# Routed experts in plain float32 on 32-column strips of the array, ring slots freed in two parts, attention scores issued earlier

## The chip, the cores and the metric

One core of a Trainium2 chip runs the kernel. The metric is the device time of one execution in microseconds, from start to end of the program. Before the change three runs took 1322.79, 1325.60 and 1331.21 us (median 1325.6).

The engines of the core work from queues of their own and meet at semaphores: PE (TensorE, with PEld for its weight loads), DVE (VectorE), ACT (ScalarE), POOL (GpSimd) and SP (SyncE), which here only issues DMAs.

## What is computed

One encoder layer over 512 tokens of width 1024, all in float32. The part around the change is the mixture of experts at its end (64 experts of hidden width 256, each token goes to 8 of them):

```python
def moe_ffn(xn, ...):
    scores = sigmoid(xf @ w_router)                  # 512 x 64; top 8 of 4 of 8 groups, weights scaled
    shared = (silu(xf @ ws_gate) * (xf @ ws_up)) @ ws_down
    ...
    def step(acc, inp):                              # one block of tokens of expert e
        xb = xf[tok]
        hb = silu(xb @ we_gate[e]) * (xb @ we_up[e])
        yb = hb @ we_down[e]
        return acc.at[tok].add(wb[:, None] * yb), None
```

Ahead of it stand two attention mixers on one input projection: A (dilated windows with 129 keys, three groups) and B (8 query heads on 2 key heads, all 512 keys), gated, projected and added.

## The kernel before, in words

Every engine's program is written out by hand, in its own order; a `Fori` loop of three experts a round repeats it for the middle experts. The stages are: norm and input projection (0 to 190 us), attention (190 to 320), gates, branch and output projection (320 to 500), router and shared expert (to about 560), the 64 routed experts, and the copy of the result.

**Attention.** 24 units of two heads for 128 queries, in the order A, B, B, B, A, B for each of four query blocks. PE computes the scores of a unit into two of four PSUM banks (an A unit in two parts, near and strided keys), DVE takes the maximum (and adds masks for A), ACT the exponential, DVE scales, PE turns the probabilities (`turn_probs`, L1580), ACT copies them, and PE multiplies with the values (`weigh`, L1597; two heads on two 64-column halves of the array). In the loop at L1608 PE issues, ahead of `turn_probs(n)`, scores up to a fixed distance: two units' parts beyond `n`.

**Routed experts.** For expert n POOL gathers up to 96 rows (`CAP`) from DRAM, PE turns them (L1496), DVE scales them into `xgT`. `gate_up` (L1687) is 8 matmuls, k = 0 to 7: the gathered rows, 96 columns, are the stationary operand, and 256 gate and 256 up weights stream by into one bank. In float32 each such matmul is two records of PE in the trace. ACT applies silu, DVE multiplies, PE turns the hidden rows (L1695). The down product (L1783 to L1789) is split: the weights (`down_high`, `down_low`) and the hidden rows (`hidden_high`, `hidden_low`) are parted by ACT, DVE and POOL into a high part in fp32r and the rest, and PE adds three products of one record each. The last expert alone takes the plain float32 `down`. ACT scales the 96 by 1024 rows (L801), and POOL adds them to the rows in DRAM by an indirect DMA (L1439), one at a time.

PE's turn for expert n: turn the gathered rows of n+1, turn the hidden rows of n-1, gate_up of n, the index product of n+4 (`place`, L1712), down of n-1.

**The ring.** Weights lie in three slots of 3 MB: gate, up, down. SP loads all three parts of expert n (L592) once the down product of n-3, the slot's last user, is done. One semaphore a slot counts the parts; PE and ACT wait for all of them.

Of the kernel before, what the change touches and what calls it, by code (L numbers as in the profile page):

```python
# [45 lines left out]
CAP = 96  # L46
FEWER = (64, 80)
# [110 lines left out]
def build(nc, a, out, xn2_rows, sum_rows):  # L158
    ctx = ExitStack()
    with ctx:  # L160
# [11 lines left out]
        with ExitStack() as under:  # L172
# [7 lines left out]
            down_high_t, down_low_t = (at(n, 2 * D) for n in ("down_high", "down_low"))  # L180
# [16 lines left out]
        hid_high_t, hid_low_t = sb("hidden_high", 2 * P, F32R), sb("hidden_low", 2 * P, F32R)  # L197
# [22 lines left out]
        branch_high, branch_low = view(down_high_t, 0, 4, HALF), view(down_low_t, 0, 4, HALF)  # L220
# [48 lines left out]
        down_high, down_low = view(down_high_t, 0, 2, D), view(down_low_t, 0, 2, D)  # L269
        hid_high, hid_low = view(hid_high_t, 0, 2, P), view(hid_low_t, 0, 2, P)  # L270
# [76 lines left out]
        ring_loaded = [sem(f"ring_loaded{i}") for i in range(NSLOT)]  # L347
# [58 lines left out]
        down_high_ready = sem("down_high_ready")  # L406
        down_low_dve = sem("down_low_ready_dve")
        down_low_pool = sem("down_low_ready_pool")
        hid_high_ready = sem("hidden_high_ready")
# [83 lines left out]
        def split_down_low(eng, waiter, ex, c, done):  # L493

            waiter.wait_ge(down_high_ready, ex.n + 1)
            _, w = ffn_parts(expert_slot(ex))
            low_of(eng, down_low[:, c, :], w[:, c, :], down_high[:, c, :]).then_inc(done, 1)


        per_slot = [3 * 16 if L_SHARED % NSLOT == i else 0 for i in range(NSLOT)]  # L500

        def wait_load(eng, n):
            eng.wait_ge(ring_loaded[n % NSLOT], per_slot[n % NSLOT])
# [4 lines left out]
        def wait_expert(eng, ex):  # L508
            s = expert_slot(ex)
            eng.wait_ge(ring_loaded[s], per_slot[s] + 48 * (ex.third + 1))  # L510

        EXPERTS_IN_0 = sum((L_EXPERT + e) % NSLOT == 0 for e in range(E))
# [34 lines left out]
        def _(sp):  # L547
# [43 lines left out]
            def load(n, dst, src):  # L591
                sp.dma_start(dst, src).then_inc(ring_loaded[n % NSLOT], 16)  # L592

            def load_ffn(n, gate, up, down):
                w = slot(n)
                load(n, w[:, 0:K * FF], gate.rearrange("(p k) f -> p (k f)", k=K))
                load(n, w[:, K * FF:2 * K * FF], up.rearrange("(p k) f -> p (k f)", k=K))
                load(n, w[:, 2 * K * FF:], down.rearrange("(p c) d -> p (c d)", c=2))
# [3 lines left out]
            load_ffn(L_SHARED, a["ws_gate"][0], a["ws_up"][0], a["ws_down"][0])  # L602
# [6 lines left out]
            def load_expert(ex, free_sem, free_at):  # L609
                if free_sem is not None:  # L610
                    sp.wait_ge(free_sem, free_at)
                n = ex.n
                load_ffn(L_EXPERT + ex.c, pick(a["we_gate"][0], n), pick(a["we_up"][0], n),
                         pick(a["we_down"][0], n))
# [8 lines left out]
            load_expert(Expert(0), out_done, 2 * T)  # L623
            store_xn2(T - 1)
            load_expert(Expert(1), out_done, 2 * T)
# [11 lines left out]
            load_expert(Expert(2), down_done, T)  # L637
            store_stream(3)
            load_expert(Expert(3), down_done, T + 1)
            with sp.Fori(0, LOOPS) as i:  # L640
                for j in range(3):
                    ex = Expert(LOOP0 + j, i)
                    load_expert(ex, down_done, ex.n + (T - 2))
            for c in range(LAST0, E):
                load_expert(Expert(c), down_done, c + T - 2)

            def further(j, e):
                sp.wait_ge(down_done, j + (E + T))
                w = ring[:, 0:SLOT]
                for i, name in enumerate(("we_gate", "we_up")):  # L650
                    sp.dma_start(w[:, i * K * FF:(i + 1) * K * FF],
                                 pick(a[name][0], e).rearrange("(p k) f -> p (k f)", k=K)
                                 ).then_inc(ring_loaded[0], 16)
                sp.dma_start(w[:, 2 * K * FF:], pick(a["we_down"][0], e).rearrange("(p c) d -> p (c d)", c=2)
                             ).then_inc(ring_loaded[0], 16)
# [12 lines left out]
        def _(act_e):  # L668
# [126 lines left out]

            def scale_rows(ex):
# [4 lines left out]
                nc.scalar.activation(y_s[ex.buf][0:CAP], bank2(4)[0:CAP], ACT.Copy,  # L801
                                     scale=w_b[0:CAP, ex.buf:ex.buf + 1]).then_inc(y_scaled, 1)
# [13 lines left out]
            def split_down_high(ex):  # L816


                wait_expert(act_e, ex)
                if isinstance(ex.n, int) and ex.n == 0:  # L820
                    act_e.wait_ge(gu_done, T)
                else:
                    act_e.wait_ge(down_done, ex.n + T)
                _, w = ffn_parts(expert_slot(ex))
                high_of(nc.scalar, down_high, w).then_inc(down_high_ready, 1)

            silu(T)
            split_down_high(Expert(0))
            for c in range(1, LOOP0):
                silu(T + c)  # L830
                scale_rows(Expert(c - 1))
                if c < E - 1:
                    split_down_high(Expert(c))
            with act_e.Fori(0, LOOPS) as i:
                for j in range(3):
                    ex = Expert(LOOP0 + j, i)
                    silu(ex.n + T)
                    scale_rows(ex.next(-1))
                    split_down_high(ex)
            for c in range(LAST0, E):  # L840
                silu(T + c)
                scale_rows(Expert(c - 1))
                if c < E - 1:
                    split_down_high(Expert(c))
# [1013 lines left out]
```

## Time and profile before

| | |
|---|---|
| median of three runs | 1325.6 us |
| the profiled execution | 1324.68 us |
| its span | 1322.8 us |
| mean granted clock of PE | 0.97 |
| busy: PE, DVE, ACT, POOL | 1206.6, 577.2, 409.4, 502.0 us |
| DMA traffic | 279.52 MB, mean 211 GB/s |

Busy time of PE counts overlapping matmuls once, so a PE that is busy all the time can still be below its rate. The DMA share is the mean over 16 DMA engines. A record is one instruction in the trace. "a <- b" in a row of waits reads: a waited for b.

### The profile page before, as it was taken

Reading aid. Unit: us, or ns where it says so; the run is one execution under the profiler, and the core shown is the slowest. Engines: PE = TensorE matmul, PEld = TensorE weight load, DVE = VectorE, ACT = ScalarE, POOL = GpSimd, SP = SyncE. Lnnn points to the kernel's source line nnn. Section 1 sums busy time; section 2 is a strip of 40 time slices with the busy share of each in tenths; the row PEclk is TensorE's granted clock in tenths of the full one; section 3 lists DMA queues with packets and bytes.
Section 4 is the critical chain, followed back from the end, with each engine's and each line's share of the span. In section 5 each row is a group of like instructions: output and inputs, shape, how many; then the busy total and the mean of one; then the engine's idle time right before and its main releaser. Section 6 shows DMA issues by size and latency. Waiting matters only on the chain.

```text
span 1322.8 us, 16791 instructions
## 1 busy us (share of the span) xinstructions
PE 1206.6 (91%) x5168; PEld 744.9 (56%) x5169; DVE 577.2 (44%) x1330; ACT 409.4 (31%) x591; POOL 502.0 (38%) x438
## 2 busy tenths in 40 slices
PE   5998877778999999999999999999999899999993
PEld 4776655556888785454554555555545454555541
DVE  6768776663333344543333333333333333333320
ACT  4334335553222332022222222222222222222220
POOL 5435321000232210153555445555555545554542
PEclk9999988998999999998998999999999999999997
DMA  5311220002322236377999789999999989998983
GB/s 181 114 65 63 67 77 1 1 1 79 105 96 64 64 143 234 126 259 266 334 312 323 283 282 332 335 338 338 340 323 320 324 283 331 323 334 286 328 287 90
DMA packets 56293, 279.52 MB, mean 211 GB/s; under 512 B 6554, under 2 KB 6682, under 8 KB 31258
## 3 DMA queue, kind: packets, MB, share of 16 engines
q1 hardware_dynamic: 44922, 243.17, 48.8%
q0 software_dynamic: 11328, 35.79, 12.2%
q8 instruction: 25, 0.41, 0.1%
q14 instruction: 18, 0.15, 0.0%
HBM read 257.57 MB, written 25.69 MB: 214 GB/s over the span
## 4 chain that ended last, share of the span: by engine, by line
PE 72%; DMA 13%; DVE 10%; issue 2%; ACT 1%; SPq 1%; POOLq 0%; POOL 0%; ACTq 0%
PE banks L1687 30%; DMA ring<-in_we_down 12%; PE banks L1525 5%; PE banks L1527 5%; PE banks L1526 5%; PE banks L1787 4%; PE banks L1789 4%; PE banks L1788 4%; PE banks L1496 3%; DVE w_low L452 3%; PE banks L1580 2%; PE banks L1597 2%; DVE prob L983 1%; DVE work L925 1%; PE banks L1572 1%
## 5 line engine op out<-in xcount | busy, mean ns | idle before, releaser
L1687 PE MATMUL banks<-ring,xT 128*96 128x512 f32 x1024 | 462.5, 606 | 22.2 <-DMA ring<-in_we_down 22.1
L1687 PEld LDWEIGHTS banks<-ring,xT 128*96 128x96 f32 x1024 | 166.6, 168 | 271.4 <-issue 246.0
L1439 POOL DMA_INDIRECT sum_rows<-pairs,work x64 | 137.6, 2149 | 118.1 <-issue 118.1
L452 POOL TENSOR_TENSOR down_low<-ring,down_high 128x1024 fp32r<-128x1024 f32 x63 | 175.5, 2786 | 0.0
L1525 PE MATMUL banks<-w_high,x_high 128*128 128x512 f32 x384 | 156.1, 406 | 10.0 <-DVE w_low L452 7.6
L1526 PE MATMUL banks<-w_low,x_high 128*128 128x512 f32 x384 | 152.0, 396 | 0.0
L1527 PE MATMUL banks<-w_high,x_low 128*128 128x512 f32 x384 | 152.0, 396 | 0.0
L794 ACT ACTIVATE xT<-banks 96x256 f32<-96x256 f32 (+1 forms) x68 | 25.8, 380 | 404.3 <-PE banks L1687 404.3
L1151 DVE TENSOR_TENSOR xT<-xT,banks 96x256 f32<-96x256 f32 (+1 forms) x68 | 28.4, 417 | 271.4 <-ACT xT L794 271.4
L452 POOL TENSOR_TENSOR w_low<-ring,w_high 128x512 fp32r<-128x512 f32 x44 | 67.1, 1547 | 194.3 <-ACT w_high L449 193.9
L1216 DVE TENSOR_TENSOR xT<-banks,small 128x384 f32<-128x384 f32 x128 | 65.4, 553 | 159.3 <-PE banks L1496 159.1
L801 ACT ACTIVATE pairs<-banks,work 96x1024 f32<-96x1024 f32 x64 | 71.0, 1110 | 181.6 <-PE banks L1789 177.8
L449 ACT CAST down_high<-ring 128x2048 fp32r<-128x2048 f32 (+1 forms) x67 | 124.7, 1861 | 0.0
L1421 POOL DMA_INDIRECT v<-xn_rows,work x64 | 65.7, 1027 | 113.4 <-issue 113.4
L1787 PE MATMUL banks<-down_high,hidden_high 128*96 128x512 f32 x252 | 102.5, 407 | 2.7
L452 DVE TENSOR_TENSOR down_low<-ring,down_high 128x1024 fp32r<-128x1024 f32 x67 | 87.8, 1310 | 32.9 <-ACT down_high L449 32.9
L1789 PE MATMUL banks<-down_high,hidden_low 128*96 128x512 f32 x252 | 99.4, 394 | 0.0
L1788 PE MATMUL banks<-down_low,hidden_high 128*96 128x512 f32 x252 | 98.8, 392 | 0.0
L1525 PEld LDWEIGHTS banks<-w_high,x_high 128*128 128x128 f32 x384 | 73.5, 191 | 29.6 <-issue 9.0
L1527 PEld LDWEIGHTS banks<-w_high,x_low 128*128 128x128 f32 x384 | 73.6, 192 | 16.1
L1526 PEld LDWEIGHTS banks<-w_low,x_high 128*128 128x128 f32 x384 | 73.8, 192 | 14.4
L1496 PEld LDWEIGHTS banks<-misc,v 96*128 96x128 f32 x512 | 66.8, 202 | 8.0 <-DMA v<-xn_rows,work 0.7
(173 smaller groups left out, 1461.6 us busy)
## 6 DMA issues: line engine op xcount, KB each, us to landing
ring<-in_we_gate SPq DMA_DIRECT2D x64, 1024.0 KB, 5.3
ring<-in_we_up SPq DMA_DIRECT2D x64, 1024.0 KB, 7.4
ring<-in_we_down SPq DMA_DIRECT2D x64, 1024.0 KB, 10.8
ring<-in_w_in SPq DMA_DIRECT2D x10, 2048.0 KB, 9.2
ring<-in_w_out SPq DMA_DIRECT2D x2, 2048.0 KB, 9.7
xs<-in_x SPq DMA_DIRECT2D x4, 512.0 KB, 5.9
ring<-in_w_branch_b SPq DMA_DIRECT2D x2, 1024.0 KB, 4.9
xn_rows<-prob SPq DMA_DIRECT2D x4, 512.0 KB, 4.0
```

The lines of the kernel that those rows point to most:

```text
L449: return eng.copy(dst, src)
L452: return eng.tensor_tensor(dst, src, high.bitcast(F32), ALU.subtract)
L801: nc.scalar.activation(y_s[ex.buf][0:CAP], bank2(4)[0:CAP], ACT.Copy, scale=w_b[0:CAP, ex.buf:ex.buf + 1]).then_inc(y_scaled, 1)
L1439: move_rows(ex, lambda rows: nc.gpsimd.indirect_dma_start(out=sum_rows[:, :], out_offset=bass.IndirectOffsetOnAxis(ap=dst_b[0:rows, ex.buf ...
L1496: ins = turn_to(bank(b0 + k // 4, m, (k % 4) * P), rows[0:m, k:D:K], ident[0:m, 0:m])
L1525: mm(dst, x_high[:, k, own], w_high[:, k, :], start=(k == 0), stop=False)
L1526: mm(dst, x_high[:, k, own], w_low[:, k, :], start=False, stop=False)
L1527: ins = mm(dst, x_low[:, k, own], w_high[:, k, :], start=False, stop=(k == K - 1))
L1687: ins = mm(bank(2)[0:m].rearrange("p (s f) -> p s f", s=2), lhs(k), w[:, :, k, :], start=(k == 0), stop=(k == K - 1))
L1787: mm(dst, high, down_high[:, c, cols], start=(c == 0), stop=False)
L1788: mm(dst, high, down_low[:, c, cols], start=False, stop=False)
L1789: ins = mm(dst, low, down_high[:, c, cols], start=False, stop=(c == 1))
```

## The change

- Routed experts: the stationary operand of `gate_up` is cut in three strips of 32 rows of the block, each on its own 32 columns of the array with its own quarter of PSUM's partitions, for the first 192 of 256 hidden columns (`F_MAIN`) of gate and up. The fourth strip computes the other 64 hidden columns already turned: the weights are stationary (every other column, `c`), the gathered rows stream by. `down` is plain float32, cut the same way: three strips take output columns 0 to 767, the fourth takes the last 256 of all three row groups. The splits into high and low parts are gone on ACT, DVE and POOL.
- silu and the product are taken over 192 columns on 128 partitions; the product of the fourth strip goes straight into `hiddenT`. The output rows are scaled by four activations in place of one.
- Each slot has two semaphores. SP loads gate and up of expert n once gate_up of n-3 is done, then down of n-1 once the down product of n-4 is done.
- PE's `place` stands ahead of gate_up; on DVE `store_places` and `one_hot` have changed places.
- Attention: `scores_before(n)` replaces the fixed distance.

```diff
+STRIP = 32
+STRIPS = CAP // STRIP
+F_MAIN = FF * 3 // 4
+D_MAIN = D * 3 // 4
+D_SIDE = D - D_MAIN
...
+            def expert_gate_up(ex):
+                load_gate_up(L_EXPERT + ex.c, pick(a["we_gate"][0], ex.n), pick(a["we_up"][0], ex.n))
+
+            def expert_down(ex):
+                load_down(L_EXPERT + ex.c, pick(a["we_down"][0], ex.n))
...
-            load_expert(Expert(2), down_done, T)
+            sp.wait_ge(gu_done, T)
+            expert_gate_up(Expert(2))
+            sp.wait_ge(down_done, T)
+            expert_down(Expert(2))
             store_stream(3)
-            load_expert(Expert(3), down_done, T + 1)
+
+            def refill(ex):
+                sp.wait_ge(gu_done, ex.n + (T - 2))
+                expert_gate_up(ex)
+                if ex.i is not None or ex.c > NSLOT:
+                    before = Expert(ex.c - 1, ex.i)
+                    sp.wait_ge(down_done, ex.n + (T - 3))
+                    expert_down(before)
+
+            refill(Expert(3))
...
-                nc.scalar.activation(y_s[ex.buf][0:CAP], bank2(4)[0:CAP], ACT.Copy,
-                                     scale=w_b[0:CAP, ex.buf:ex.buf + 1]).then_inc(y_scaled, 1)
+                weight = w_b[:, ex.buf:ex.buf + 1]
+                nc.scalar.activation(y_s[ex.buf][0:CAP, 0:D_MAIN], bank2(4)[0:CAP, 0:D_MAIN], ACT.Copy,
+                                     scale=weight[0:CAP])
+                for q in range(STRIPS):
+                    rows = slice(q * STRIP, (q + 1) * STRIP)
+                    ins = nc.scalar.activation(y_s[ex.buf][rows, D_MAIN:D],
+                                               bank2(4)[CAP:P, q * D_SIDE:(q + 1) * D_SIDE], ACT.Copy,
+                                               scale=weight[rows])
+                ins.then_inc(y_scaled, 1)
...
-                split_down_low(nc.gpsimd, g, Expert(c), 1, down_low_pool)
...
+            def scores_before(n):
+
+                taken = n + 1 if n + 1 < NU and UNITS[n + 1][0] == "A" else n
+                return min((FIRST[taken + 1] if taken + 1 < NU else len(SCORES)) + 2, len(SCORES))
+
...
-                    ahead = min(FIRST[n] + (3 if UNITS[n][0] == "B" else 4), len(SCORES))
-                    for s in range(scored, ahead):
+                    for s in range(scored, scores_before(n)):
                         score(s)
-                    scored = ahead
+                    scored = max(scored, scores_before(n))
                     turn_probs(n)
...
             def expert_gate_up(ex):
-                wait_expert(pe, ex)
+
+                wait_gate_up(pe, ex)
                 pe.wait_ge(gT_ready, ex.n + 1)
-                gate_up(ex.n + T, lambda k: xgT[ex.buf][:, k, :], expert_slot(ex))
+                wait_for(pe, hid_ready, ex.n + T)
+                w, _ = ffn_parts(expert_slot(ex))
+                main, side = bank(2, 2 * F_MAIN).rearrange("p (s f) -> p s f", s=2), strip(bank(2), STRIPS)
+                for k in range(K):
+                    x = xgT[ex.buf][:, k, :]
+                    for q in range(STRIPS):
+                        mm(strip(main, q), x[:, q * STRIP:(q + 1) * STRIP], w[:, :, k, 0:F_MAIN],
+                           start=(k == 0), stop=(k == K - 1))
+                    for s in range(2):
+                        for c in range(2):
+                            part = 2 * s + c
+                            ins = mm(side[:, part * CAP:(part + 1) * CAP], w[:, s, k, F_MAIN + c:FF:2], x,
+                                     start=(k == 0 and part == 0), stop=(k == K - 1), skip_group_check=True)
+                ins.then_inc(gu_done, 1)
...
-                for half in range(2):
-                    dst, cols = bank(4 + half)[0:CAP], slice(half * HALF, (half + 1) * HALF)
-                    for c in range(2):
-                        high, low = hid_high[:, c, 0:CAP], hid_low[:, c, 0:CAP]
-                        mm(dst, high, down_high[:, c, cols], start=(c == 0), stop=False)
-                        mm(dst, high, down_low[:, c, cols], start=False, stop=False)
-                        ins = mm(dst, low, down_high[:, c, cols], start=False, stop=(c == 1))
+                _, w = ffn_parts(expert_slot(ex))
+                hT = hidT[ex.buf]
+                for c in range(2):
+                    first, last = (c == 0), (c == 1)
+                    for q in range(STRIPS):
+                        mm(strip(bank(4), q), hT[:, c, q * STRIP:(q + 1) * STRIP], w[:, c, 0:HALF],
+                           start=first, stop=last)
+                    for q in range(2):
+                        mm(strip(bank(4), STRIPS)[:, q * D_SIDE:(q + 1) * D_SIDE],
+                           hT[:, c, q * STRIP:(q + 1) * STRIP], w[:, c, D_MAIN:D],
+                           start=(first and q == 0), stop=last, skip_group_check=True)
+                    for q in range(STRIPS):
+                        mm(strip(bank(5, D_MAIN - HALF), q), hT[:, c, q * STRIP:(q + 1) * STRIP], w[:, c, HALF:D_MAIN],
+                           start=first, stop=last)
+                    ins = mm(strip(bank(5, D_SIDE), STRIPS), hT[:, c, 2 * STRIP:3 * STRIP], w[:, c, D_MAIN:D],
+                             start=first, stop=last)
                 ins.then_inc(down_done, 1)
...
-                turn_hidden(ex.n + (T - 1))
+                turn_hidden_packed(ex.next(-1))
                 if isinstance(ex.n, int) and ex.n == 1:
                     place(Expert(AHEAD))
-                expert_gate_up(ex)
                 if ex.i is not None or ex.c + AHEAD < E:
                     place(ex.next(AHEAD))
+                expert_gate_up(ex)
                 expert_down(ex.next(-1))
```

How the instructions stand, in three places.

PE, one turn of the expert loop, before. L1496 turns the gathered rows, L1695 the hidden rows, L1687 is gate_up, L1712 the index product, L1787 to L1789 the down product (the three stand four times).

```order
L1496 MATMUL banks<-misc,v 128x96 x8
L1695 MATMUL banks<-misc,xT 128x96 x2
L1687 MATMUL banks<-ring,xT 96x512 x8
L1712 MATMUL banks<-tables 96x6 x4
L1787 MATMUL banks<-down_high,hidden_high 96x512
L1788 MATMUL banks<-down_low,hidden_high 96x512
L1789 MATMUL banks<-down_high,hidden_low 96x512
```

The same turn now. The first two rows of gate_up, L1794 (three strips) and L1799 (the fourth), stand eight times, the last four rows twice.

```order
L1504 MATMUL banks<-misc,v 128x96 x8
L1808 MATMUL banks<-misc,xT 96x96 x2
L1724 MATMUL banks<-tables 96x6 x4
L1794 MATMUL banks<-ring,xT 32x384 x3
L1799 MATMUL banks<-xT,ring 32x96 x4
...
L1824 MATMUL banks<-ring,hiddenT 32x512 x3
L1827 MATMUL banks<-ring,hiddenT 32x256 x2
L1831 MATMUL banks<-ring,hiddenT 32x256 x3
L1833 MATMUL banks<-ring,hiddenT 32x256
```

PE's 8 matmuls of gate_up have become 56 and the 12 of down 18, all on 32 columns, and the index product stands ahead of gate_up.

SP, the loads of experts 2 and 3, before (L592 is a load, L630 a store of the residual rows).

```order
L592 DMA ring<-in_we_gate 128x2048 [waits down_done]
L592 DMA ring<-in_we_up 128x2048
L592 DMA ring<-in_we_down 128x2048
L630 DMA sum_rows<-xs 128x1024 [waits shared_added]
L592 DMA ring<-in_we_gate 128x2048 [waits down_done]
L592 DMA ring<-in_we_up 128x2048
L592 DMA ring<-in_we_down 128x2048
```

And now, where L589 loads gate and up, L593 down.

```order
L589 DMA ring<-in_we_gate 128x2048 [waits gate_up_done]
L589 DMA ring<-in_we_up 128x2048
L593 DMA ring<-in_we_down 128x2048 [waits down_done]
L629 DMA sum_rows<-xs 128x1024 [waits shared_added]
L589 DMA ring<-in_we_gate 128x2048 [waits gate_up_done]
L589 DMA ring<-in_we_up 128x2048
```

The gate and up weights wait for gate_up, and the down weights of expert 3 have moved behind the next expert's pair.

PE in attention, around the third B unit of a query block, before. L1563 and L1568 are scores of an A unit, L1572 of a B unit, L1580 turns probabilities, L1597 weighs values.

```order
L1568 MATMUL banks<-pairs 128x128 x4
L1580 MATMUL banks<-misc,prob 128x128 x8
L1597 MATMUL banks<-work,v 64x128
L1597 MATMUL banks<-ring,v 64x128
...
L1572 MATMUL banks<-pairs 128x512 x2
L1563 MATMUL banks<-pairs 128x512 x2
L1580 MATMUL banks<-misc,prob 128x128 x12
```

Now, with L1576 for the strided A scores, L1580 and L1571 for the scores of B and A, L1593 for the turning and L1610 for the weighing.

```order
L1576 MATMUL banks<-pairs 128x128 x4
L1580 MATMUL banks<-pairs 128x512 x2
L1571 MATMUL banks<-pairs 128x512 x2
L1593 MATMUL banks<-misc,prob 128x128 x8
L1610 MATMUL banks<-work,v 64x128
L1610 MATMUL banks<-ring,v 64x128
...
L1593 MATMUL banks<-misc,prob 128x128 x12
```

Two score products have moved ahead of one turning and one weighing.

## Rows read from the trace of the kernel before

**Rows 1.** The trace by windows: each engine's busy us (and count), granted clock, DMA share, GB/s.

```profile
574.00:1287.00 713.00, 688.10 (x2549) 364.00 (x2549) 256.26 (x661) 201.00 (x185) 356.20 (x302) 0.98 0.92 317
```

**Rows 2.** The DMA table of 574 to 1287 us: packets, MB, share of 16 engines.

```profile
q1 hardware_dynamic: 26352, 191.90, 70.4%
q0 software_dynamic: 10694, 33.83, 21.1%
```

**Rows 3.** PE in order of time, one turn: start, us, line, out<-in, shapes, count.

```profile
903.20 1.02 PE L1496 MATMUL banks<-misc,v 96*128 96x96 f32 x8
904.29 7.03 PE L1687 MATMUL banks<-ring,xT 128*96 128x512 f32 x16
911.16 0.30 PE L1712 MATMUL banks<-tables 128*96 x4
911.53 0.44 PE L1787 MATMUL banks<-down_high,hidden_high 128*96 128x512 f32 x1
914.33 0.91 PE L1496 MATMUL banks<-misc,v 96*128 96x96 f32 x7
```

**Rows 4.** Windows again: a late load, the next window, and a full one.

```profile
715.40:726.50 11.10, 8.25 (x21) 3.47 (x20) 3.40 (x7) 2.90 (x2) 5.59 (x5) 0.69 0.97 329
726.50:737.60 11.10, 11.10 (x44) 6.02 (x43) 4.24 (x11) 3.28 (x3) 2.01 (x3) 1.00 0.50 174
948.50:959.60 11.10, 11.03 (x44) 5.89 (x43) 4.24 (x11) 3.22 (x4) 6.12 (x5) 1.00 1.00 343
```

**Rows 5.** PE in the attention stage: the 64-column products, and a dense window.

```profile
202.20 0.32 PE L1597 MATMUL banks<-work,v 128*64 128x128 f32 x1
202.20 0.32 PE L1597 MATMUL banks<-ring,v 128*64 128x128 f32 x1
202.36 0.27 PE L1597 MATMUL banks<-work,v 128*64 128x128 f32 x1
202.47 0.27 PE L1597 MATMUL banks<-work,v 128*64 128x128 f32 x1
...
265.14:270.79 5.65, 5.65 (x66) 4.21 (x65) 3.75 (x10) 3.99 (x10) 0.00 (x0) 1.00 0.00 0
```

**Rows 6.** The scatters, line 1439: issue to landing.

```profile
DMA to landing us min/median/max: 4.7/8.6/9.9
```

**Rows 7.** The chain that ended last, last 36 us: start, us, what.

```profile
1286.90 7.11 PE banks L1687 x16
...
1299.79 5.18 DMA sum_rows<-pairs,work
...
1306.61 1.42 POOL sum_rows L1439
```

**Rows 8.** Start of the expert stage, in order of time: PE's first gate_up, SP's next load.

```profile
559.56 2.31 PE L1687 MATMUL banks<-ring,xT 128*96 128x512 f32 x5
...
573.61 0.33 SPq L592 DMA_DIRECT2D ring<-in_we_gate  x1
```

**Rows 9.** ACT in order of time: scaling the output rows of one expert.

```profile
903.53 1.11 ACT L801 ACTIVATE pairs<-banks,work 96x1024 f32<-96x1024 f32 x1 [2.94 <-PE banks L1789]
```

**Rows 10.** Attention in order of time, a place before branch A; then the sum of such waits.

```profile
253.64 0.33 DVE L967 TENSOR_SCALAR small<-small 128x1 f32<-128x1 f32 x2
...
255.02 1.09 PE L1580 MATMUL banks<-misc,prob 128*128 128x128 f32 x8 [2.24 <-DVE prob L983]
...
257.50 1.99 PE L1572 MATMUL banks<-pairs 64*128 64x512 f32 x8
...
258.68 1.23 DVE L972 TENSOR_REDUCE small<-banks 128x2 f32<-128x1024 f32 x1 [3.19 <-PE banks L1572]
...
261.21 1.53 PE L1580 MATMUL banks<-misc,prob 128*128 128x128 f32 x12 [1.73 <-DVE prob L983]
...
PE banks L1580 <- DVE prob L983: 30.0, 15, 2.6
```

More of the change, by code:

```diff
@@ L268, in build @@
         y_s = [view(pairs_t, i * D, D) for i in range(3)]
-        down_high, down_low = view(down_high_t, 0, 2, D), view(down_low_t, 0, 2, D)
-        hid_high, hid_low = view(hid_high_t, 0, 2, P), view(hid_low_t, 0, 2, P)
+        hidT = [view(hidT_t, i * 2 * CAP, 2, CAP) for i in range(3)]
         junk1 = view(work_t, 0, D)
@@ L346, in build @@
         dst_copied = sem("row_index_copied")
-        ring_loaded = [sem(f"ring_loaded{i}") for i in range(NSLOT)]
+        gu_loaded = [sem(f"gate_up_loaded{i}") for i in range(NSLOT)]
+        fd_loaded = [sem(f"down_loaded{i}") for i in range(NSLOT)]
         ones_ready = sem("ones_ready")
@@ L491, in split_low, with wait_gate_up, wait_down @@
                 low_of(eng, w_low[:, k, :], chunk[:, k, :], w_high[:, k, :]).then_inc(done, 1)
[L493 to L503, printed above, removed]
+        SHARED_IN = [int(L_SHARED % NSLOT == i) for i in range(NSLOT)]
         def expert_slot(ex):
             return (L_EXPERT + ex.c) % NSLOT
-        def wait_expert(eng, ex):
+        def wait_gate_up(eng, ex):
             s = expert_slot(ex)
-            eng.wait_ge(ring_loaded[s], per_slot[s] + 48 * (ex.third + 1))
-        EXPERTS_IN_0 = sum((L_EXPERT + e) % NSLOT == 0 for e in range(E))
+            eng.wait_ge(gu_loaded[s], 32 * (SHARED_IN[s] + ex.third + 1))
+        def wait_down(eng, ex):
+            s = expert_slot(ex)
+            eng.wait_ge(fd_loaded[s], 16 * (SHARED_IN[s] + ex.third + 1))
+        LOADS_IN_0 = SHARED_IN[0] + sum((L_EXPERT + e) % NSLOT == 0 for e in range(E))
         def ffn_parts(s):
@@ L794, in silu, with silu_packed @@
                 nc.scalar.activation(act_s[0:m], bank(2, FF)[0:m], ACT.Silu).then_inc(silu_ready, 1)
+            def silu_packed(u):
+                act_e.wait_ge(gu_done, u + 1)
+                wait_for(act_e, hid_ready, u)
+                nc.scalar.activation(act_s[:, 0:F_MAIN], bank(2, F_MAIN), ACT.Silu).then_inc(silu_ready, 1)
             def scale_rows(ex):
@@ L814, in _ @@
                 silu(u, P)
[L816 to L828, printed above, removed]
+            silu_packed(T)
             for c in range(1, LOOP0):
-                silu(T + c)
+                silu_packed(T + c)
                 scale_rows(Expert(c - 1))
-                if c < E - 1:
-                    split_down_high(Expert(c))
             with act_e.Fori(0, LOOPS) as i:
@@ L1260, in turn @@
                     store_gT(ex.next(1))
-                store_hidT_parts(ex.next(-1))
-                split_down_low(nc.vector, v, ex.next(-1), 0, down_low_dve)
-                ahead = ex.i is not None or ex.c + AHEAD < E
-                if ahead:
-                    one_hot(ex.next(AHEAD))
+                store_hidT_packed(ex.next(-1))
+                if ex.i is not None or ex.c + AHEAD < E:
+                    store_places(ex.next(AHEAD))
                 slot_weight(ex)
-                product(ex.n + T)
-                if ahead:
-                    store_places(ex.next(AHEAD))
+                product_packed(ex)
+                if ex.i is not None or ex.c + AHEAD + 1 < E:
+                    one_hot(ex.next(AHEAD + 1))
             for c in range(1, LOOP0):
@@ L1276, in _ @@
                 turn(Expert(c))
-            store_hidT(T + E - 1)
+            store_hidT_packed(Expert(E - 1))
             def list_further():
@@ L1814, in _ @@
                 turn(Expert(c))
-            turn_hidden(T + E - 1)
+            turn_hidden_packed(Expert(E - 1))
             expert_down(Expert(E - 1))
```

105 lines of the change are left out of this document (53 added, 52 removed).

## The prediction, made before the result was known

> **What bounds the kernel now.** I read the busy time by stage first, then the DMA shares, the DMA table of the expert stage, one turn of the expert loop on TensorE, the scatters, and last the attention stage.
>
> The routed experts take most of the span. From 574 us, when the load of expert 3 is issued, to 1287 us, when the last load has landed, PE is busy for 688 of 713 us, and the DMA engines are busy for 0.92 of the time at a granted clock of 0.98 [rows 1]. Both look full, so the question is which one sets the pace. In this stretch 61 experts are loaded (3 to 63; at 3.146 MB each that is the 191.90 MB of queue q1), so an expert costs 713/61 = 11.69 us. The DMA queues need (70.4% + 21.1%) x 713 / 61 = 10.70 us of full-rate work for one expert [rows 2]. An undisturbed turn of PE is 914.33 - 903.20 = 11.13 us [rows 3]. So neither explains 11.69. The windows do: in one window a load is late, PE is busy for 8.25 of 11.10 us and the DMA share is 0.97; in the next PE is full and the DMA share falls to 0.50 [rows 4]. A slot is loaded again only when the whole expert in it is done, so the late load makes PE late, and PE's lateness leaves the queue empty. Each engine pays for the jitter of the other.
>
> **The change, part by part.**
>
> *Gate and up.* Per expert 8 matmuls of 96 columns by 512 (16 records of PE) become 8 times 3 strips by 384 and 4 side matmuls by 96 on the fourth strip: 8 x 7 x 2 = 112 records. The old ones take 911.16 - 904.29 = 6.87 us, 0.429 us for each record of 512 columns [rows 3]. If the four strips run side by side, each carries 2 x 384 columns for each k, 0.644 us, and 8 of them 5.15 us. Does that happen? Where the kernel already uses 64-column halves, in the product of probabilities and values, two float32 matmuls on different columns start within 0.01 us of each other, and the next pair 0.11 us later [rows 5], which is the time of one record of 128 columns. Two strips overlap fully; four are not shown.
>
> *Down.* 12 matmuls of the high and low parts take 914.33 - 911.53 = 2.80 us [rows 3]. Now each strip carries, for each c, two records of 512 and two of 256 columns: 2 x (2 x 0.429 + 2 x 0.215) = 2.57 us. The splits on ACT, DVE and POOL go. They lay beside PE work (ACT 201, DVE 256 and POOL 356 us busy of 713 [rows 1]), so I count them at nothing.
>
> *Switches of array form.* From the transposes at full width to the strips and back, four times an expert. The nearest row: the first pair after eight full-width transposes takes 0.16 us where the next ones take 0.11 [rows 5]. 4 x 0.05 = 0.2 us, with 0 and 1 us as ends.
>
> *PE's turn after:* 0.86 + 0.23 for the transposes (904.29 - 903.20), 0.37 for the index product, 5.15, 2.57 and 0.2 give 9.4 us. That is below the DMA's 10.70, so PE stops being the bound and its saving beyond that is idle time.
>
> *Slots freed in two parts.* The load of the gate and up weights of expert n now follows gate_up of expert n-3, not its down product, and SP then waits for the down product of n-4, which PE has finished before. What is queued behind that wait is only the next pair of loads, which waits for later work anyway. Some 6 MB stand in the queue where 3 MB did, so the queue doesn't empty. The period is then that of the DMA: 10.70 at a share of 1.00, 10.92 at 0.98 (the windows with a backlog show 0.97 and 1.00 [rows 4]). The bounds are 10.7 and 11.2.
>
> *Scatters.* Each waits for the one before: median 8.6 us from issue to landing, 9.9 at most [rows 6], and 1306.61 - 1304.97 = 1.64 us from a landing to the next issue on POOL [rows 7]. That chain gives 10.24 us an expert, 11.54 if all were like the slowest. It is nearly as long as the DMA's period, so I take 10.95 for both together. Three buffers let single slow scatters pass.
>
> *Start of the stage.* Expert 3's load goes out at 573.6 now. The first gate_up, whose slot it takes, is done at 559.56 + 2.31 = 561.9 [rows 8], so the stream starts 12 us earlier. PE's first turns (9.4 us) demand more than the queue can give, so it is full once the second gate_up is done (561.9 + 1.4 + 5.2, about 568 us). The last load lands at 561.9 + 61 x 10.95 = 1229.9, against 1286.9 [rows 7]: 57 us. The last gate_up needn't wait for the down weights and is 1.7 us shorter; together about 3 us more. Scaling the output rows becomes one activation over 768 columns and three over 256, where one over 1024 takes 1.11 us [rows 9]; that is some 1 us later for each scatter, hidden in the loop and paid once in the tail. Sum: 57 + 3 - 1 = 59 us less.
>
> *Attention scores.* Where the next unit is of branch A, PE now issues two more score products before it turns the probabilities. The banks are empty at 253.97; before, PE idled until 255.02 for the scaled probabilities, did the turning and weighing, and issued those scores at 257.50; DVE waited 3.19 us for them and PE then 1.73 us for DVE [rows 10]. With the scores done at 255.1, DVE's maximum starts about 3.2 us earlier and so does the turning of the next unit, which PE began at 261.21. There are 7 such places: 22 us. The waits of PE for those scaled probabilities sum to 30.0 us in 15 places [rows 10], the upper end; the lower end is 0, or 7 us lost, if each score only pushes the turning back by its own 1 us. I take 18, nearer to the worked-out place, since ACT's copies fill part of the gap.
>
> **Sum.** The profiled execution took 1324.7 us (span 1322.8), 0.9 below the median of 1325.6. 1324.7 - 59 - 18 = **1248 us**. The bounds: period 10.7 and 18 + 5 us less give 1228; period 11.2 and no attention gain give 1248 + 15 + 18 = 1281.
>
> **Rivals.**
>
> 1. *PE stays the bound, in part.* If strips overlap incompletely, gate_up takes 6.5 to 7.4 us and the turn 10.8 to 11.7. At 11.4, 1248 + 61 x 0.45 = 1275 us. For it: four strips are shown nowhere. Against: the pairs are perfect. Chance 0.13. The Trainium skill ("TensorE: Matmul & The Clock Gate", Part 3) states 2.38 times for three column tiles of 32 by 512; by that, an estimate, gate_up would be 5.15 x 3 / 2.38 = 6.5 us, and the DMA would still bind.
>
> 2. *Slower: issue.* 112 + 36 = 148 matmul records, each with a weight load of its own, now stand where 16 + 12 were. If PE's queue can't be fed at that rate, the strips starve. The densest long stretch of before has 66 matmuls and 65 loads in 5.65 us [rows 5], 43 ns a record; nothing shows that it could be denser for longer. At 43 ns the 224 records of gate_up (matmuls and weight loads) take 9.6 us and the 72 of down 3.1 us, the turn is 14.4 us, and the time 1248 + 61 x 3.45 = 1458 us. It decides from a turn of 10.95 + 77/61 = 12.2 us, where the gains of 77 us are used up; that is 36 ns a record and 8.0 us for gate_up. For it: bursts faster than that (pairs above) may have stood ready in the queue. Against: that stretch is full for another reason, its streaming. Chance 0.10. By the Trainium skill ("TensorE: Matmul & The Clock Gate", Part 1) the sequencer may spend about 62 ns on a matmul, which binds where the array's work is shorter; here that would be 112 x 62 = 6.9 us, rival 1 and not this one.
>
> 3. *The scatter chain binds near its slow end*, because a queue that is always full delays each scatter to 9.9 us: 11.54 us an expert, 1248 + 61 x 0.59 = 1284 us; without the attention gain 1302. Chance 0.09.
>
> 4. *The change doesn't do what it says:* the loads pace themselves as before and attention shifts its wait to another place: 1325 less the 12 us of the start, 1313. Chance 0.03 for all of about no change.
>
> Granted clock: it was 0.69 in the window in which PE idled for 2.9 us [rows 4]. After the change PE idles some 1.5 us a turn, in two pieces. Should the clock stay at the 1.2 GHz level, gate_up and down cost 15.4 us and the case is like rival 2; its chance is in that 0.10.
>
> **How the numbers follow.** My forecast has 0.65; it holds 1228 to 1281. Rivals 1 and 3 lie between 1262 and 1302. The range 1228 to 1300 leaves out rival 2, rival 4 and a few hundredths at either end. About 1% (13 us) is what a measurement can tell here. Faster by more: 0.65 + 0.13 + 0.09 = 0.87; the same: 0.03; slower: 0.10.
>
> **What would show it.** Gate_up: span from its first to last record, 5.2 us if right, over 6.5 for rival 1, over 8 for rival 2. Four strips' matmuls should start together. DMA share 0.97 or more from 600 us to the last load, with no window at 0.5; PE waiting for loads in most turns. Loads 10.9 us apart. If the scatters' interval is their landing time plus 1.6 us throughout, rival 3 is it. In attention the waits of PE for scaled probabilities fall from 30 us to about 12, and the stage shortens by 18 us. The forecast is wrong if PE never waits for a load.

## The result, and where the time went

The changed kernel takes **1209.15 us** (median of ten runs, 1206.91 to 1214.08) where the kernel before takes 1325.39; the ratio is 0.913, with a 95% interval of 0.910 to 0.916. It lies 39 us below the forecast of 1248 and below the range (1228 to 1300). The sign was right, and so was the mechanism in outline: PE's turn falls below the DMA engines' time for an expert, and they set the pace. The period of the expert stage, the largest term of the sum, was mis-sized, and attention by less.

The stretch that answers to [rows 1] runs from the load of expert 3 to the start of the last gate_up. The first row below is that stretch, the second its steady part (busy time of each engine, granted clock, DMA share, GB/s):

```profile
core 0: us, PE busy (x) PEld busy (x) DVE busy (x) ACT busy (x) POOL busy (x), PEclk, DMA share, GB/s
535.87:1169.45 633.58, 591.97 (x10042) 526.04 (x10043) 185.42 (x624) 161.55 (x308) 181.63 (x244) 0.99 1.02 357
580.00:1100.00 520.00, 486.15 (x8274) 432.11 (x8269) 153.59 (x512) 134.63 (x257) 152.59 (x204) 0.99 1.02 359
```

The same 61 experts take 633.6 us instead of 713: 10.39 us each, not 11.69. PE is no longer full (0.93), and the DMA share is 1.02. The share adds up the time of packets on 16 engines and can pass 1.00 where packets overlap. That is the ceiling I had put at 0.98. The DMA table of the steady part (packets, MB, share):

```profile
q1 hardware_dynamic: 21699, 158.05, 79.4%
q0 software_dynamic: 9054, 28.76, 22.8%
```

158.05 MB are 50.2 experts, 10.35 us each. The packets' time for one expert is (79.4% + 22.8%) x 520 / 50.2 = 10.58 us, against 10.70 before [rows 2]. The work is nearly the same; it is done without a pause, and more of it overlaps. A share near 1.00 alone doesn't say that the DMA engines are the bound: two of the runs below (`free_and_scores`, `half_down`) show 1.01 at 333 and 340 GB/s while PE is full and waits for no load. It takes the waits and the GB/s beside it.

One turn of PE, in which all four strips begin within 0.1 us of each other, for each half of each k (start, duration, line, operation, matmul records; in brackets what ended idle time):

```profile
900.00 0.53 PE L1794 MATMUL banks<-ring,xT 128*32 128x384 f32 x3 [0.64 <-DMA ring<-in_we_up]
900.02 0.52 PE L1799 MATMUL banks<-xT,ring 128*32 128x96 f32 x4
900.34 0.50 PE L1794 MATMUL banks<-ring,xT 128*32 128x384 f32 x3
900.37 0.49 PE L1799 MATMUL banks<-xT,ring 128*32 128x96 f32 x4
...
905.18 0.60 PE L1824 MATMUL banks<-ring,hiddenT 128*32 128x512 f32 x3
...
908.01 1.13 PE L1504 MATMUL banks<-misc,v 96*128 96x96 f32 x8
908.98 0.34 PE L1808 MATMUL banks<-misc,xT 96*96 96x96 f32 x2
909.15 0.30 PE L1724 MATMUL banks<-tables 128*96 x4
910.49 0.53 PE L1794 MATMUL banks<-ring,xT 128*32 128x384 f32 x3 [1.03 <-DMA ring<-in_we_up]
```

Gate_up takes 905.18 - 900.00 = 5.18 us (forecast 5.15), down and the switch to the transposes 2.83 (2.57 + switches), and the turn without its wait 10.49 - 1.03 = 9.46 us (9.4). Before the queue is backed up, SP's loads, each released by a gate_up, follow PE's own pace:

```profile
566.33 0.33 SPq L589 DMA_DIRECT2D ring<-in_we_gate  x1
...
575.78 0.33 SPq L589 DMA_DIRECT2D ring<-in_we_gate  x1
...
585.12 0.33 SPq L589 DMA_DIRECT2D ring<-in_we_gate  x1
...
594.52 0.33 SPq L589 DMA_DIRECT2D ring<-in_we_gate  x1
```

They are 9.4 us apart: PE asks for more than the DMA engines give, so the backlog grows, until the down weights, the last of an expert's three loads, take 25 us to land (10.8 before) and PE begins to wait. What PE waited for in the whole execution (us in total, times, longest):

```profile
PE banks L1794 <- DMA ring<-in_we_up: 23.9, 32, 1.7
PE banks L1504 <- DMA v<-xn_rows,work: 17.4, 26, 1.6
...
PE banks L1593 <- DVE prob L990: 10.5, 9, 2.4
```

The first two rows are the loads and the gathers, the third the scaled probabilities of attention, 30.0 us before [rows 10].

The chain of waits no longer runs through PE's gate_up but through the scatters, one behind the other for the whole stage. Four of its pieces:

```profile
864.84 8.88 DMA sum_rows<-pairs,work
...
875.26 9.48 DMA sum_rows<-pairs,work
...
886.53 7.77 DMA sum_rows<-pairs,work
...
896.05 9.35 DMA sum_rows<-pairs,work
```

The landing times of all 64 scatters:

```profile
DMA to landing us min/median/max: 4.7/8.4/10.3
```

In the chain they start 10.42, 11.27 and 9.52 us apart. This is the sign that I had named for rival 3, and a reader of this chain alone would say that the scatters set the pace. Whether they do is the question of the experiments.

The 117.3 us between the two spans (1322.8 and 1205.5 us), beside the forecast:

| part | measured | forecast |
|---|---|---|
| attention: first branch product, then all up to the experts, earlier | 24.6 | 18 |
| load of expert 3 earlier, beyond that (573.61 - 535.87 - 24.6) | 13.1 | 11.7 |
| 61 experts (713.3 - 633.6) | 79.7 | 45.3 |
| from the last gate_up to the end | -0.1 | 2 |

### The profile page after: what moved, and what is told of

Read it like the earlier page. It is cut to its first block, busy times and chain, and to the rows that moved or that the text cites. A ratio compares the mean times of both kernels' runs of the same rounds, so it can differ in the third digit from the quotient of the medians.

```text
span 1205.5 us, 31902 instructions
## 1 busy us (share of the span) xinstructions
PE 1087.9 (90%) x12852; PEld 900.0 (75%) x12853; DVE 499.3 (41%) x1268; ACT 369.2 (31%) x720; POOL 318.7 (26%) x375
## 4 chain that ended last, share of the span: by engine, by line
DMA 44%; PE 31%; DVE 12%; issue 6%; POOLq 4%; ACT 1%; POOL 0%; SPq 0%; ACTq 0%
DMA sum_rows<-pairs,work 42%; PE banks L1533 6%; PE banks L1534 6%; PE banks L1535 6%; DVE w_low L453 3%; POOLq L1416 3%; PE banks L1593 2%; PE banks L1699 2%; PE banks L1610 2%; DVE prob L990 1%; DVE work L932 1%; PE banks L1504 1%; PE banks L1799 1%; DMA v<-xn_rows,work 1%; PE banks L1646 1%
## 5 line engine op out<-in xcount | busy, mean ns | idle before, releaser
L1794 PE MATMUL banks<-ring,xT 128*32 128x384 f32 x3072 | 348.2, 493 | 24.0 <-DMA ring<-in_we_up 23.9
L1799 PE MATMUL banks<-xT,ring 128*32 128x96 f32 x4096 | 355.0, 248 | 0.0
L1799 PEld LDWEIGHTS banks<-xT,ring 128*32 128x32 f32 x4096 | 341.2, 111 | 0.0
L1452 POOL DMA_INDIRECT sum_rows<-pairs,work x64 | 98.7, 1543 | 312.8 <-issue 312.8
L1794 PEld LDWEIGHTS banks<-ring,xT 128*32 128x32 f32 x3072 | 119.3, 109 | 27.7 <-DMA ring<-in_we_up 27.1
L1824 PE MATMUL banks<-ring,hiddenT 128*32 128x512 f32 x768 | 133.4, 596 | 2.1 <-ACT pairs L823 2.1
L1827 PE MATMUL banks<-ring,hiddenT 128*32 128x256 f32 x512 | 132.3, 381 | 0.0
L819 ACT ACTIVATE pairs<-banks,work 96x768 f32<-96x768 f32 x64 | 57.4, 896 | 153.0 <-PE banks L1833 153.0
L823 ACT ACTIVATE pairs<-banks,work 32x256 f32<-32x256 f32 x192 | 89.9, 468 | 2.4
L1504 PE MATMUL banks<-misc,v 96*128 96x96 f32 x512 | 72.2, 284 | 17.8 <-DMA v<-xn_rows,work 17.4
```

The lines of the kernel that those rows point to most:

```text
L823: ins = nc.scalar.activation(y_s[ex.buf][rows, D_MAIN:D], bank2(4)[CAP:P, q * D_SIDE:(q + 1) * D_SIDE], ACT.Copy, scale=weight[rows])
L1452: move_rows(ex, lambda rows: nc.gpsimd.indirect_dma_start(out=sum_rows[:, :], out_offset=bass.IndirectOffsetOnAxis(ap=dst_b[0:rows, ex.buf ...
L1504: ins = turn_to(bank(b0 + k // 4, m, (k % 4) * P), rows[0:m, k:D:K], ident[0:m, 0:m])
L1794: mm(strip(main, q), x[:, q * STRIP:(q + 1) * STRIP], w[:, :, k, 0:F_MAIN], start=(k == 0), stop=(k == K - 1))
L1799: ins = mm(side[:, part * CAP:(part + 1) * CAP], w[:, s, k, F_MAIN + c:FF:2], x, start=(k == 0 and part == 0), stop=(k == K - 1), skip_gro ...
L1824: mm(strip(bank(4), q), hT[:, c, q * STRIP:(q + 1) * STRIP], w[:, c, 0:HALF], start=first, stop=last)
```

## Experiments

**Each part by itself.** Three kernels start from the kernel before, two from the changed kernel. `attn_alone` only has the new rule for the scores:

```
- ahead = min(FIRST[n] + (3 if UNITS[n][0] == "B" else 4), len(SCORES))
- for s in range(scored, ahead):
+ for s in range(scored, scores_before(n)):
```

> The kernel before with only the new rule for when attention scores are issued; experts, splits and loads as before. If the rule gives the same gain alone as in the whole change, all markers behind attention move by 24.6 us (so they did between the two traces), and the time is 1325 - 24.6 = 1301 us. If part of the gain in the trace comes from something else that changed with it (the places of buffers, ScalarE's work), it is less: 1307 us, as I had forecast with 18, or more.

1314.65 us beside 1330.81 for the kernel before on the same chip, ratio 0.989 [0.985, 0.993]: 16 us, less than either number expected. Yet the stage itself gained in full: the branch products started 25.8 us earlier. The experts lost it again, at 11.9 us each (147.93 MB of loads in 560 us), with a DMA share of only 0.90 and PE waiting:

```profile
580.00:1100.00 520.00, 497.70 (x1848) 263.27 (x1847) 186.48 (x484) 144.24 (x132) 254.04 (x218) 0.98 0.90 312
```

The reverse, `old_scores`, is the changed kernel with the three old lines:

> The changed kernel with the old rule for the attention scores. Alone in the kernel before, the new rule moved every marker behind attention by 25.9 us but the time by only 1.1% (15 us); its experts took 11.9 us each in that profile where 11.7 was usual. Theory J, the rest was lost in the jitter between loads and PE, which the changed kernel no longer has: here the rule is worth its full 24.6 us, 1234 us. Theory P, the rule costs something that the experts always pay: 1224 us.

1235.16 us beside the changed kernel's 1209.15 and 1206.35: 26 to 29 us by the medians, 23 to 25 by the ratios to the kernel before. Theory J holds: in the changed kernel the rule is worth what attention gains. In this trace the branch products start at 325.3 us, against 326.0 in the kernel before and 301.5 in the changed one, so 23.8 of the 24.6 us are the rule's.

`free_alone` has the kernel before's products with slots freed in two parts:

```
- load_expert(ex, down_done, ex.n + (T - 2))
+ refill(ex)
...
+ sp.wait_ge(gu_done, ex.n + (T - 2))
+ expert_gate_up(ex)
...
+     sp.wait_ge(down_done, ex.n + (T - 3))
+     expert_down(before)
```

> The kernel before with only its slots freed in two parts: the gate and up weights are loaded again after gate_up, the down weights after the down product. PE's turn stays 11.13 us. Theory: the jitter of the loads is what made 11.69 of it, and a deeper queue takes that away; period 11.15 to 11.25 us, 61 x 0.5 = 30 us less, and the stream starts some 7 us earlier, of which nothing is left when PE sets the pace: 1290 to 1300 us. Rival: the wait is for DMA throughput, which is 10.4 to 10.7 us of work an expert, and depth doesn't matter: 1315 to 1325 us.

1293.3 us beside 1330.81, ratio 0.974 [0.970, 0.979], 37 us less. The jitter is gone: PE is busy for 516.7 of 520 us and waits for no load, and the scatters are 11.16 us apart, which is PE's own turn.

```profile
580.00:1100.00 520.00, 516.73 (x1962) 276.80 (x1963) 198.15 (x515) 153.97 (x141) 272.41 (x233) 1.00 0.99 333
```

`free_and_scores` joins both:

> The kernel before with two parts of the change: slots freed in two parts, and the new rule for the scores; the experts' products as before. Alone they gave 37 and 15 us. If the two-part slots take away the jitter in which the gain of the scores was lost, together they give 37 + 25 = 62 us: 1264 to 1270 us, and the products on strips are worth the remaining 55 to 60 us. If the two gains simply add, 1275 us or more.

1266.41 us beside 1324.21, ratio 0.956 [0.951, 0.962]: 4.4% less, more than the 1.1% and 2.6% of the two alone, though by less than the three intervals together can tell. Between the profiled executions of `free_alone` and this one lie 22 us, where `attn_alone` gave 16. The stretch, in which PE waits for no load:

```profile
580.00:1100.00 520.00, 516.72 (x1966) 277.82 (x1965) 198.09 (x515) 154.00 (x141) 271.58 (x235) 1.00 1.01 333
```

What is left to the changed kernel, 57 us, is the products on strips, with the new place of the index product, which no run has by itself.

`strips_whole` is the changed kernel with whole slots freed (`refill` waits for down_done, then loads all three):

> The changed kernel, with a slot loaded again only as a whole, after its down product, as before. PE's turn is 9.4 us without waits. Theory A, the two parts are needed to keep the queue full: the DMA share falls from 1.02 to 0.97 or so, the period is 10.8 to 11.1 us instead of 10.39, 1235 to 1255 us. Theory B, the faster PE alone gives a queue that never empties, since a load takes longer to land than a turn of PE: at most 0.5% from the changed kernel, 1209 to 1215 us.

1223.47 us, between the two theories. A share of 1.02 is reached without the two parts, so theory B is right on the queue; but the rate is 351 GB/s, not 359 (10.60 us an expert instead of 10.35), and the stream starts later. With strips the two-part slots are worth 14 us by the medians (9 by the ratios), without them 37 (34).

**Which bound: DMA throughput or the scatter chain?** `free_scatters` takes the chain away and leaves the bytes:

```
- g.wait_ge(scattered[before.buf], 16 * before.third)
- out=sum_rows[:, :],
+ out=(sum_rows, *others)[ex.buf][:, :],
```

> The changed kernel, but the scatters of the three buffers add into three tensors in DRAM, so that none waits for the one before; only a third of the routed experts reaches the output. The bytes are the same. In the changed kernel every scatter goes out 1.6 to 2 us after the landing of the one before, 61 times in a row. Theory D, the DMA engines (share 1.02) set the period of 10.39 us and the chain has only adapted to it: 1203 to 1210 us, the loads' spacing unchanged. Theory S, the chain sets it, through the gather that stands behind each scatter on GpSimd's queue: the period falls towards PE's 9.4 us, by 0.4 to 1.0 us, 1150 to 1185 us.

1209.31 us, the same as with the chain. The share stays at 1.02 with 358 GB/s. The chain was not the bound, although it fills the chain of waits.

`half_down` leaves the chain and takes bytes away:

```
- sp.dma_start(slot(n)[:, 2 * K * FF:], down.rearrange("(p c) d -> p (c d)", c=2)
+ wide = 2 * D if whole else D
+ sp.dma_start(slot(n)[:, 2 * K * FF:2 * K * FF + wide],
+              down.rearrange("(p c) d -> p (c d)", c=2)[:, 0:wide]
...
```

> The changed kernel with only half of each expert's down weights loaded from expert 3 on (0.52 MB of 3.15 less; the other half is what an earlier expert left, so the output is another). The DMA work falls to 8.23 x 2.62/3.15 + 2.34 = 9.2 us an expert, 9.0 at a share of 1.02. Theory D, throughput of the DMA engines is the bound and PE is next: the period falls to PE's own turn of 9.4 us, 1209 - 61 x 0.97 = 1150 us, with PE hardly waiting. Theory L, latency: what sets the period is a chain of landing times (scatter chain, then gather, then PE): it falls only as far as landings get shorter, to 9.7 to 10.1 us, 1168 to 1190 us.

1161.02 us, 48 less. The period is PE's: scatters 9.4 us apart, PE full, and one wait of 0.5 us left for it. First the stretch, then PE's waits in it:

```profile
580.00:1100.00 520.00, 519.44 (x8970) 464.46 (x8972) 165.86 (x553) 146.45 (x278) 157.20 (x219) 1.00 1.01 340
```

```profile
PE banks L1507 <- DMA v<-xn_rows,work: 0.5, 1, 0.5
```

The scatters landed sooner (median 6.4 us instead of 8.3 to 8.4), so the chain shrank with the load on the queues. Theory D holds; of the 11 us above its 1150 some 7 are the first turns, which ran at 9.4 in the changed kernel already and which I had counted as 10.39. `gather_early` asks whether PE's waits for gathers cost anything:

```
- gather(ex.next(3))
+ gather(ex.next(4))
```

> The changed kernel with each gather issued one expert earlier on GpSimd's queue: gather n+4 instead of n+3 stands ahead of scatter n-1. PE waited 15 us for gathers and 18 for loads. Theory D, the DMA engines are the bound: the waits for gathers vanish and those for loads grow by as much, no change within 0.5%. If the gathers' waits added to the bound, 15 us less: 1192 us.

1208.01 us. The waits for gathers are gone and those for loads grew from 18.6 to 31.9 us in the same stretch; only the label of the wait changed. `fewer_rows` tried to lower the DMA work itself:

> The changed kernel with five sizes of gather and scatter (56, 64, 72, 80, 96 rows) instead of three (64, 80, 96): by this input's counts 68.6 rows an expert instead of 72.5, 5% less. If DMA work is the bound, that saves 5% of 2.34 us, 0.12 us an expert at most, and half of it if only the scatters carry the surplus rows: 4 to 7 us less, 1202 to 1205 us. If the bound is elsewhere, or the packets of the surplus rows cost nothing, no change.

1212.99 us, ratio 0.913 [0.909, 0.918]: no gain. The bytes of the software queue fell by some 3%, but the loads' packets took as much more time (79.9% of the stretch for fewer loads). So the saving is too small to be seen, or was used up by more and smaller transfers; the runs don't tell which.

**What is the ceiling of 1.02?** `up_on_scalar` moves a third of the load bytes to a second hardware queue:

```
  silu_packed(ex.n + T)
+ load_up(ex.next(3))
```

`load_up` issues the DMA from ScalarE, and SP no longer does.

> The changed kernel, with the up weights of expert n+3 loaded from ScalarE's DMA queue, behind the Silu of expert n, instead of from SyncE's; bytes, slots and moments are the same. Theory R, the 359 GB/s at a share of 1.02 are what the 16 DMA engines or the memory give, whatever the queue: within 0.5% of the changed kernel. Theory Q, one hardware queue beside the software queue leaves gaps between packets on each engine (the share passes 1.00 only by as much as packets of the two queues overlap), and a third queue fills them: share over 1.05, period 10.0 us or less, 1209 - 61 x 0.4 = 1185 us or less. Slower, if ScalarE's issue of a load delays the Silu or scaling that PE waits for: by up to 0.4 us an expert, but PE has 1 us to spare.

1241.08 us, where the changed kernel itself ran beside it on the same chip (`after_again`):

> The changed kernel itself, beside the next one on the same chip: 1209 us, 0.913 of the kernel before.

That took 1206.35 us, ratio 0.911 [0.907, 0.915]. I had foreseen a slower kernel only through ScalarE's issue, not this: the share fell to 0.99, PE waited 50.5 us for gathers and not at all for loads, scatters took up to 11.6 us and came 10.8 us apart. The stretch, PE's waits in it, and the scatters' landing times:

```profile
580.00:1100.00 520.00, 469.46 (x7845) 420.34 (x7848) 145.93 (x487) 127.49 (x243) 139.47 (x193) 0.97 0.99 346
```

```profile
PE banks L1516 <- DMA v<-xn_rows,work: 50.5, 40, 3.1
```

```profile
DMA to landing us min/median/max: 4.8/8.9/11.6
```

Two kernels then took this apart. `up_scalar_gather_early` adds the early gathers:

> Up weights on ScalarE's queue and gathers one expert early, a complete kernel. With the up weights alone on that queue it took 1241 us: share 0.99, PE waiting 50 us for gathers, scatters 10.8 us apart, which is their landing (median 8.9 us, up to 11.6) and 1.6 us. If what PE lacked were only the gather, stuck behind a scatter: PE's waits for gathers vanish, 1206 to 1212 us. If the chain of scatters itself is the bound, the early gathers help only until the scatters are three experts behind: 1225 to 1241 us.

1238.53 us: hardly better, so it is not the gather's place behind one scatter. `up_scalar_free` takes the chain of scatters away instead:

> Up weights on ScalarE's queue, and the scatters of the three buffers into three tensors, so that none waits for the one before (a third of the experts reaches the output). Theory R, 1.02 is what the engines give with any number of queues, and the 1241 us of the run with the chain were the chain's: 1205 to 1212 us. Theory Q, three queues fill gaps that two leave: share 1.05 or more, 1185 us or less. If it stays at 1230 or more, three queues are slower by themselves.

1219.2 us. Without the chain the share is 1.02 again (354 GB/s) and PE waits for loads. So 1.02 isn't a matter of the number of queues, and with a third queue the chain of scatters does bind: by the medians 22 of the 35 us are its (27 of 34 by the ratios). The rest goes with a lower rate and waits for down weights, not taken further. What in the engines or the memory sets the 359 GB/s stays open. The Trainium skill ("DMA: Bandwidth & Descriptors", "Issuing engines are not separate DMA queues") says that DMAs from several engines run on the same 16 DMA engines and save only issue time. Here this agrees, 354 GB/s against 358, and the chain makes it a loss.

**How far do strips overlap?** `strip_after_strip` gives the same matmuls in another order, `for q` outside `for k`:

> The changed kernel with the gate_up matmuls of an expert in another order: all eight k of strip 0, then of strip 1, strip 2, and the side strip last, instead of strip by strip within each k. If TensorE overlaps strips only where neighbours in the program lie on different strips, 24 matmuls of 0.644 us follow each other and then the side strip's 5.15 us: gate_up takes 15.5 + 5.1 = 20.6 us, an expert 24.8, and the time is 1209 + 64 x 14.4 = 2130 us. If each strip ran on by itself with a queue of its own, gate_up stays near 5.2 us and the time at 1209.

1901.49 us (one execution). The rows of one gate_up: five records of one strip alone, 0.32 us apart; a place where a record of strip 1 and the first of strip 2 run side by side (the rows don't name the strip; it follows from counting 16 records for each); all three main strips but their last records; the side strip's rest; and the next down product.

```profile
905.66 1.80 PE L1794 MATMUL banks<-ring,xT 128*32 128x384 f32 x5
...
913.77 0.52 PE L1794 MATMUL banks<-ring,xT 128*32 128x384 f32 x2
...
905.66 12.18 PE L1794 MATMUL banks<-ring,xT 128*32 128x384 f32 x45
...
918.37 4.21 PE L1801 MATMUL banks<-xT,ring 128*32 128x96 f32 x49
...
922.34 0.63 PE L1826 MATMUL banks<-ring,hiddenT 128*32 128x512 f32 x3
```

Gate_up takes 922.34 - 905.66 = 16.7 us, against 5.18 in the interleaved order and 20.6 without any overlap. Strip 2 began at 913.46 us, beside a record of strip 1 (913.45) that had three more behind it (913.77, 914.10, 914.42). So the overlap is real, but here a record of another strip began only once no more than three records ahead of it were still to begin.

## Why the forecast was right in kind and wrong in size

- **What bounds the kernel before.** Right: neither engine alone, but the jitter between them. `free_alone` removes it and lands on PE's turn of 11.16 us.
- **Gate_up, down, turn.** Right within 0.1 us: 5.18, 2.83 with its switch, and 9.4 to 9.46. Rivals 1 and 2 fall with it. One strip alone needs 16 x 0.32 = 5.2 us for its eight k, and four side by side need 5.18. The Trainium skill ("TensorE: Matmul & The Clock Gate", Part 3) has 2.38 times for three column tiles; here four gave 4. Its 62 ns for a matmul (Part 1, which states it for hardware decoding switched off) isn't the bound here, if each record counts as one: 112 records in 5.18 us are 46 ns each.
- **The period: the step that failed.** I took the DMA work rightly (10.70; it was 10.58) and divided it by a share of 0.98, then added a little for the scatters, 10.95. The measured share is 1.02: 10.58 / 1.02 = 10.4. The 0.56 us between 10.95 and 10.39, 61 times, are 34 us, nearly all of the 39. The 0.97 and 1.00 came from two windows of 11 us [rows 4]. In the first a load was late; in the second PE was full, and loads went out one turn of 11.1 us apart and landed after about 10.8, so hardly anything stood waiting. I read both as what a full queue gives, and took even 1.00 as the bound for the low end of the range. No row of before held a queue that stayed full, so 10.7 was no lower bound. Nor are share and packet time fixed sizes to divide by each other: in `free_and_scores` the packets of one expert add up to 11.20 us, at 1.01, for the same bytes. What changed is the rate, from 343 GB/s in the fullest window to 359.
- **Scatters.** I charged them 0.03 us above the DMA period, as two bounds near each other. They cost nothing here (`free_scatters`), though the sign that I gave for rival 3, intervals of landing plus 1.6 us throughout, was there. The sign was ill chosen: landing times stretch with the load on the queues, so a chain that is nearly as long as the period looks like the bound. Only taking it away tells. It is near: the third queue made it the bound.
- **Attention.** 24.6 instead of 18, within my bounds. PE's waits for scaled probabilities fell from 30.0 to 10.5 us, forecast about 12. The stretch from 190 us to the first branch product, in the kernel before, the changed one and `old_scores`:

```profile
190.00:326.03 136.03, 103.38 (x857) 72.76 (x857) 80.03 (x222) 73.73 (x155) 5.07 (x4) 0.90 0.02 6
190.00:301.50 111.50, 96.63 (x857) 67.31 (x858) 81.72 (x222) 73.04 (x155) 5.08 (x4) 0.95 0.03 8
190.00:325.30 135.30, 103.34 (x857) 73.10 (x858) 79.65 (x221) 73.77 (x155) 5.08 (x4) 0.90 0.02 7
```

  PE idles 17.8 us less (32.65 and 14.87 us), as forecast. The rest is its own work: the same 857 records take 96.6 us instead of 103.4, with a granted clock of 0.95 instead of 0.90. The sum had no term for that. The kernel before would have kept only 16 of the 24.6.
- **Start.** Right within 1.4 us. **Tail.** The 2 us of gain weren't there.
- **The clock.** Granted 0.99 in the stage although PE idles for 7% of it; the case of a TensorE at 1.2 GHz didn't come.

## What to carry to other kernels

A resource that looks full at 0.92, with windows at 1.00, may still have more to give once nothing ever empties its queue: the low end of a range belongs below the best short window. A gain ahead of a stage in which two engines pay for each other's jitter can be lost there, so remove the jitter first. A wait that goes can give back more than its length, when the granted clock rises with it (6.8 us on top of 17.8 in attention). And a chain of waits that passes through one operation from end to end names what came last, not what binds; shrink one thing at a time (the chain, then the bytes) before believing it.

## What was not expected of the hardware

- The DMA share can stay at 1.02 for 600 us, with 351 to 360 GB/s. It is the same with two queues and, without the chain of scatters, with three. It can also be 1.01 at 333 GB/s, with PE as the bound.
- A third queue made the scatters of the software queue slower (median 8.9 us, up to 11.6, against 8.3 and 10.0) and cost 35 us, 22 of them by way of their chain.
- Matmuls on different 32-column strips overlap fully, four deep, when they are interleaved in the program. Strip after strip only the last four of a strip's 16 records overlap with the next strip's: 5.18 against 16.7 us for the same matmuls.
